# The head of a fused diffusion block: conditioning in columns, tokens turned before modulation

## The diff under test

The conditioning weight is loaded by rows, in eight pieces of 128 x 2048, and is the stationary operand: 16 products of two columns for each piece, which all add up in one bank as columns. The bias is loaded into columns with the small vectors. Latent tokens are loaded, normalised and turned one tile of 128 at a time, between the pieces, and stored unmodulated in `hT`. When scale and shift are there, modulation and split go over one feature tile (128 features, 1,024 tokens) after the other, and the first four units of the input product (`zm`: i and ff of head 0) follow tile by tile. The context is loaded last, turned behind three of these units, and has its products for i and ff in a bank of its own (`zc`). Two more pairs of split buffers serve the first two units. The preparation of head 0 starts before its last q product, and the gate products (`ga`) of head 0 are moved from head 1's levels to the front of head 0's.

```diff
-    steps += [("ada_cols", n) for n in range(4)] + [("ada_turn",)]
-    steps += [("norm_s", 0), ("norm_s", 1), ("norm_x", 0), ("norm_s", 2), ("norm_x", 1),
-              ("h_split", 1), ("norm_x", 2), ("h_split", 2), ("h_split", 0)]
+    steps += [("ada", k) for k in range(4)] + [("x_norm", 0), ("x_norm", 1), ("x_turn", 0), ("x_norm", 2), ("x_turn", 1)]
+    steps += [("ada", 4), ("x_norm", 3), ("x_turn", 2), ("x_norm", 4), ("x_turn", 3), ("x_norm", 5), ("x_turn", 4)]
+    steps += [("x_norm", 6), ("x_turn", 5), ("ada", 5), ("x_norm", 7), ("x_turn", 6), ("x_turn", 7), ("ada", 6), ("ada", 7)]
+    steps += [("modulate",), ("h_split",)]
...
-    steps += [("z", "i", 0, 0), ("z", "i", 0, 1)] + z_units(0)[:2] + [("v_turn", 0)] + z_units(0)[2:6]
-    steps += [("prepare", 0, part) for part in range(3)]
+    steps += [("zm", "i", 0, 0), ("zm", "ff", 0, 0), ("c_norm", 0), ("c_norm", 1), ("zm", "i", 0, 1), ("c_turn",)]
+    steps += [("zm", "ff", 0, 1), ("zc", "i"), ("zc", "ff"), ("z", "fb", 0, 0), ("z", "fb", 0, 1), ("z", "q", 0, 0)]
+    steps += [("prepare", 0, 0), ("z", "q", 0, 1), ("prepare", 0, 1), ("v_turn", 0), ("z", "ga", 0, 0), ("prepare", 0, 2)]
...
-        gate = [("z", "ga", h - 1, kh) for kh in range(2)] if h else []
-        steps += [("level", h, 0)] + ([("v_turn", h)] if h else []) + [("level", h, 1), fill[0]]
+        gate = [("z", "ga", h - 1, kh) for kh in range(2)] if h > 1 else []
+        steps += [("level", h, 0), ("v_turn", h) if h else ("z", "ga", 0, 1), ("level", h, 1), fill[0]]
...
+            for k in range(3):
+                load_ada(k)
+            load_x(0)
+            load_x(1)
+            load_ada(3)
+            load_x(2)
+            load_x(3)
+            load_ada(4)
+            for t in range(4, NT):
+                load_x(t)
+            for k in range(5, NK):
+                load_ada(k)
+            for i in range(Z_RAW):
+                load_z(i)
+            for t in range(NTC):
+                sp.dma_start(xbuf[NT + t], ctx_in[0, t * P:(t + 1) * P, :]).then_inc(d_x[NT + t], 16)
...
TensorE:
+                    for m in range(16):
+                        mm = nc.tensor.matmul(bank[:, 2 * m:2 * m + 2], ada_at[k][:, m * P:(m + 1) * P], csilu[:, :, k],
+                                              start=(k == 0 and m == 0), stop=(k == NK - 1 and m == 15))
...
ScalarE, h_split:
+                    for k, cut in h_parts():
+                        s, b = scale1[:, k, 0:1], shift1[:, k, 0:1]
+                        nc.scalar.activation(h_hi[:, k, cut], hT[:, k, cut], ACT.Identity, bias=b, scale=s).then_inc(h_hi_done, 1)
+                        if k % 2:
+                            nc.scalar.activation(hT[:, k, :], hT[:, k, :], ACT.Identity, bias=b, scale=s).then_inc(h_whole, 1)
+                        if k in (3, 5):
+                            split_z(2 + k // 5)
...
VectorE, h_split:
+                        if k % 2:
+                            dve.wait_ge(h_whole, k // 2 + 1)
+                        else:
+                            step(nc.vector.tensor_scalar(hT[:, k, cut], hT[:, k, cut], scale1[:, k, 0:1], shift1[:, k, 0:1],
+                                                         ALU.mult, ALU.add))
+                        nc.vector.tensor_tensor(h_lo[:, k, cut], hT[:, k, cut], h_hi[:, k, cut].bitcast(F32),
+                                                ALU.subtract).then_inc(h_lo_done, 1)
```

More of the change, by code:

```diff
@@ L49 @@
 COL = dict(q=0, ff=AW, fb=2 * AW, i=3 * AW, ga=4 * AW, zb=5 * AW, u=6 * AW, v=7 * AW, gate=8 * AW)
-SLOTS = 4
 BLK = NK * HALF
@@ L181, in build @@
     STEPS = schedule()
-    UNITS_Z = [st for st in STEPS if st[0] in ("z", "wide")]
+    UNITS_Z = [("z",) + st[1:] if st[0] == "zm" else st for st in STEPS if st[0] in ("z", "zm", "wide")]
     z_index = {st: i for i, st in enumerate(UNITS_Z)}
@@ L211, in build @@
         hcT = r_c[:].rearrange("p (k t) -> p k t", k=NK)
-        wslot = [r[:, s * BLK:(s + 1) * BLK].rearrange("p (k n) -> p k n", k=NK) for r in (r_w, r_v) for s in range(2)]
+        ada_at = [r_w[:, 2048 * i:2048 * (i + 1)] for i in range(4)] + [
+            r_b[:, 4096:6144], r_b[:, 6144:8192], r_v[:, 0:2048], r_v[:, 2048:4096]]
         V = [r_v[:, 1024 * i:1024 * (i + 1)].rearrange("p (t n) -> p t n", t=NT) for i in range(2)]
@@ L227, in build @@
                            A=r[:, 6144:7168].rearrange("p (c t) -> p c t", c=NT)))
[L229 to L232, removed]
+        xbuf = [r_a[:, D * t:D * (t + 1)] for t in range(NT)] + [r_b[:, D * t:D * (t + 1)] for t in range(NTC)]
         zb = r_b[:, 4096:8192].rearrange("p (t n) -> p t n", t=NT)
@@ L258, in build @@
         wz = place("wz", AT_V + 4096 + Z_RAW * PART, 2 * Z_PAIRS * PART, F32R)
-        wz_hi = [wz[:, 2 * u * PART:(2 * u + 1) * PART].rearrange("p (k n) -> p k n", k=4) for u in range(Z_PAIRS)]
-        wz_lo = [wz[:, (2 * u + 1) * PART:(2 * u + 2) * PART].rearrange("p (k n) -> p k n", k=4) for u in range(Z_PAIRS)]
+        wz_first = place("wz_first", AT_B + 2048, 4 * PART, F32R)
+        wz_two = [w[:, 2 * u * PART:2 * (u + 1) * PART].rearrange("p (s k n) -> p s k n", s=2, k=4)
+                  for w, n in ((wz_first, 2), (wz, Z_PAIRS)) for u in range(n)]
+        wz_hi, wz_lo = [w[:, 0] for w in wz_two], [w[:, 1] for w in wz_two]
         o_hi = place("o_hi", AT_W + 2 * BLK, H * T, F32R)[:].rearrange("p (k t) -> p k t", k=H)
@@ L278, in build @@
         half_pow = sb("half_pow", [P, 32])
-        small = sb("small", [16, P])
-        cols = sb("cols", [P, 16])
+        small = r_oa[0:32, 0:P]
+        cols = sb("cols", [P, 32])
         gate_add = sb("gate_add", [P, 8])
@@ L359, in build, with turn_stream, z_stream @@
         S2 = Psum(banks[6:8], sem("s_full"), dict(act=sem("s_drained_act"), dve=sem("s_drained_dve")))
+        def turn_stream(st):
+            return S2 if st[1] % 2 else L
+        def z_stream(name, h, j):
+            return S2 if j == 2 and h == 0 and name in ("i", "ff") else G
         def wide_stream(t):
@@ L365, in build @@
             k = st[0]
-            if k in ("small", "ada_cols", "ada_turn"):
+            if k == "small" or st == ("ada", 0):
                 G.plan(st, "dve")
-            elif k == "norm_x":
-                for kk in range(NK):
-                    G.plan(st + (kk,), "act" if kk % 2 else "dve")
+            elif k == "x_turn":
+                for j in range(2):
+                    turn_stream(st).plan(st + (j,), ("act", "dve")[j])
+            elif k == "c_turn":
+                for j in range(4):
+                    (L, S2)[j // 2].plan(st + (j,), "dve")
+            elif k == "zm":
+                if st[3] == 0:
+                    for j in range(2):
+                        G.plan(("zj",) + st[1:3] + (j,), "act")
+            elif k == "zc":
+                S2.plan(("zj", st[1], 0, 2), "act")
             elif k == "z":
@@ L418, in build @@
                     G.plan(st + (j,), "dve")
-        w_full = [sem(f"w_full{s}") for s in range(SLOTS)]
+        ada_full = [sem(f"ada_full{k}") for k in range(NK)]
         d_small, d_mod, d_row, d_late, d_mask, d_tab, d_ws = (sem(n) for n in ("d_small", "d_mod", "d_row", "d_late", "d_mask", "d_tab", "d_ws"))
-        d_x = [sem(f"d_x{g}") for g in range(3)]
+        d_x = [sem(f"d_tile{t}") for t in range(NT + NTC)]
         d_xre = [sem("d_xre0"), sem("d_xre1")]
@@ L463, in build @@
         f_out = [sem("f_out_pool"), sem("f_out_dve")]
-        d_fins = [sem(f"d_fin{t}") for t in range(NT)]
         def at(e, u):
@@ L485, in both, with pair_of, h_parts @@
             return cut.rearrange("p two (b g) -> p b two g", g=2 * m)[:, :, :, 0:m]
[L487 to L492, removed]
+        def pair_of(i):
+            return i if i < 2 else 2 + (i - 2) % Z_PAIRS
+        def h_parts():
+            return [(0, slice(0, HALF)), (0, slice(HALF, T))] + [(k, slice(0, T)) for k in range(1, NK)]
         def z_jobs(st):
@@ L497, in z_unit_used, with within @@
         def z_unit_used(i):
-            def within(st):
-                return st[3] == 0 if st[0] == "z" else st[2] < NK - 1
+            def within(n):
+                u = UNITS_Z[n]
+                return n >= 4 and (u[3] == 0 if u[0] == "z" else u[2] < NK - 1)
             st = UNITS_Z[i]
-            if within(st):
-                return z_used, sum(within(u) for u in UNITS_Z[:i + 1])
+            if i < 4:
+                return S2.filled(("zj", st[1], 0, 2))
+            if within(i):
+                return z_used, sum(within(n) for n in range(i + 1))
             return G.filled(z_jobs(st)[-1]) if st[0] == "z" else S2.filled(("wj", st[1], NT - 1))
@@ L536, in _, with load_ada, load_x, load_z @@
             sp.dma_start(craw[:, 1, :], c_ctx.rearrange("(p k) -> p k", k=NK)).then_inc(d_mod, 16)
[L537 to L553, removed]
+            def load_ada(k):
+                sp.dma_start(ada_at[k], ada_w[0, :, 0:2048].rearrange("(p k) n -> p k n", k=NK)[:, k, :]).then_inc(ada_full[k], 16)
```

(221 more changed lines are left out.)

85 lines of the change are left out of this document (14 added, 71 removed).

## The computation

```python
sh1, sc1, g1, sh2, sc2, g2 = jnp.split(silu(c) @ ada_w + ada_b, 6)       # ada_w is 1024 x 6144
csh1, csc1, *_ = jnp.split(silu(c_ctx) @ ada_w + ada_b, 6)
h_lat = rmsnorm(x,   norm_w[0]) * (1 + sc1)  + sh1                        # 1024 tokens x 1024 features
h_ctx = rmsnorm(ctx, norm_w[0]) * (1 + csc1) + csh1                       # 256 tokens
z = h_lat @ w_in                                                          # q, ff, fb, i, ga, zb, u, v, gates
s_f, s_b = context_states(h_ctx, w_in[:, :2048], ...)                     # q, ff, fb, i of the context
...                                                                       # HGRN2 scan, Fourier, spatial gating, merge
x = x + g1 * rmsnorm(y, norm_w[1])
x = x + g2 * rmsnorm(moe(rmsnorm(x, norm_w[2]) * (1 + sc2) + sh2), norm_w[3])
```

## Baseline

| what | value |
| --- | --- |
| median of three runs | 1869.72 us (1867.47 to 1870.45) |
| the profiled execution | 1868.76 us, its span 1866.9 us |
| granted TensorE clock, mean | 0.953 |
| TensorE busy | 1684.3 us, 90% of the span |
| VectorE busy | 1067.4 us, 57% |
| ScalarE busy | 784.9 us, 42% |
| GpSimd busy | 274.4 us, 15% |
| memory, mean over the span | 175 GB/s |

### Profiler output for the unedited kernel

One profiled execution on the slowest core, in us unless ns is written; L12 is line 12 of the kernel. 1 busy time (PEld: TensorE's weight loads), 2 busy tenths in 40 slices (PEclk: granted clock), 3 DMA queues, 4 the chain that ended last, 5 costly groups with the idle time before them and its releaser, 6 DMA issues.

```text
span 1866.9 us, 21517 instructions
## 1 busy us (share of the span) xinstructions
PE 1684.3 (90%) x8101; PEld 1388.5 (74%) x8101; DVE 1067.4 (57%) x1184; ACT 784.9 (42%) x949; POOL 274.4 (15%) x254
## 2 busy tenths in 40 slices
PE   6497999999999989999999989809999999999990
PEld 1486898988888678888787768707888888888870
DVE  1516545555522352245455455476898898898865
ACT  2532243343322331121121133326777777777752
POOL 0002202020000100001111110061222222221203
PEclk9698999999999999999999999858999999999995
DMA  8030101010113021223443523376999999999975
GB/s 314 28 115 18 31 26 29 24 35 23 35 40 105 4 64 48 72 90 105 127 130 108 163 93 112 132 256 246 397 389 398 399 389 398 394 391 398 392 288 191
DMA packets 152121, 326.47 MB, mean 175 GB/s; under 512 B 8930, under 2 KB 71026, under 8 KB 152050
## 3 DMA queue, kind: packets, MB, share of 16 engines
q1 hardware_dynamic: 147444, 308.74, 45.0%
q0 software_dynamic: 4608, 16.78, 3.6%
HBM read 300.32 MB, written 25.17 MB: 174 GB/s over the span
## 4 chain that ended last, share of the span: by engine, by line
PE 74%; DVE 12%; DMA 7%; ACT 3%; issue 2%; SPq 1%; POOL 1%; DVEq 0%; ACTq 0%; POOLq 0%
PE bank L969 9%; PE bank L967 9%; PE bank L968 9%; DMA r_v<-in_w_in 6%; PE bank L713 5%; PE bank L714 5%; PE bank L715 5%; PE bank L666 3%; PE bank L881 3%; PE bank L882 3%; PE bank L883 3%; DVE r_oa L1600 2%; PE bank L768 2%; PE bank L739 2%; PE bank L741 2%
## 5 line engine op out<-in xcount | busy, mean ns | idle before, releaser
L1693 DVE TENSOR_TENSOR w_lo<-r_w,w_hi 128x2048 fp32r<-128x2048 f32 x186 | 424.5, 2290 | 61.9 <-ACT w_hi L1279 61.9
L1279 ACT CAST w_hi<-r_w 128x2048 fp32r<-128x2048 f32 x186 | 356.1, 1915 | 88.6 <-PE bank L969 88.6
L967 PE MATMUL bank<-w_hi,m_x 128*128 128x512 f32 x512 | 206.3, 403 | 0.0
L969 PE MATMUL bank<-w_hi,m_x 128*128 128x512 f32 x512 | 201.2, 393 | 0.0
L968 PE MATMUL bank<-w_lo,m_x 128*128 128x512 f32 x512 | 200.7, 392 | 0.0
L1384 DVE TENSOR_TENSOR wm<-r_v,wm 128x512 fp32r<-128x512 f32 x72 | 59.5, 829 | 215.2 <-ACT wm L1052 215.1
L1052 ACT CAST wm<-r_v 128x512 fp32r<-128x512 f32 x72 | 43.5, 620 | 301.3 <-DMA r_v<-in_w_in 210.2
L713 PE MATMUL bank<-h_hi,wz 128*128 128x512 f32 x384 | 156.7, 408 | 9.5 <-DVE wz L1377 9.5
L881 PE MATMUL bank<-h_hi,wm 128*128 128x512 f32 x384 | 154.4, 402 | 10.8 <-ACT r_v L1226 5.7
L714 PE MATMUL bank<-h_lo,wz 128*128 128x512 f32 x384 | 152.3, 397 | 0.0
L715 PE MATMUL bank<-h_hi,wz 128*128 128x512 f32 x384 | 152.1, 396 | 0.0
(11 more groups left out here) (294 smaller groups left out, 3267.1 us busy)
## 6 DMA issues: line engine op xcount, KB each, us to landing
r_w<-in_exp_w SPq DMA_DIRECT2D x192, 1024.0 KB, 8.8
r_v<-in_w_in SPq DMA_DIRECT2D x112, 256.0 KB, 3.0
r_c<-in_ada_w SPq DMA_DIRECT2D x16, 1024.0 KB, 5.3
r_v<-in_w_branch SPq DMA_DIRECT2D x24, 256.0 KB, 6.2
r_w<-in_ada_w SPq DMA_DIRECT2D x2, 2048.0 KB, 11.3
r_v<-in_ada_w SPq DMA_DIRECT2D x2, 2048.0 KB, 19.7
moe<-r_w SPq DMA_DIRECT2D x8, 512.0 KB, 4.1
r_v<-in_x SPq DMA_DIRECT2D x8, 512.0 KB, 5.1
```

Source lines behind the costliest of these rows:

```text
L967: nc.tensor.matmul(bank[:], x_hi, whi[to][:, k, cut], start=first, stop=False)
L969: mm = nc.tensor.matmul(bank[:], x_lo, whi[to][:, k, cut], start=False, stop=last)
L1279: nc.scalar.copy(whi[slot(u)], raw[slot(u)]).then_inc(hi_done, 1)
L1693: nc.vector.tensor_tensor(wlo[slot(u)], raw[slot(u)], whi[slot(u)].bitcast(F32), ALU.subtract).then_inc(lo_done, 1)
```

## A guess before measuring

The prediction took one chain of conditioning, token turns and split to bound the first 86 us. Its terms, 39 - 5 + 4 + 2 = 40 us won, gave 1830 us, range 1820 to 1842.

## On the chip

About level: a run takes 0.34% less time than it did.

The changed kernel takes 1863.05 us, the median of 14 runs (1859.63 to 1866.44), against 1869.59 us before, also of 14 runs: a ratio of 0.9966, 95% interval 0.9957 to 0.9974. That is 6.5 us faster, outside the forecast range of 1820 to 1842 us, and about a sixth of the 40 us that were forecast. The profiled execution took 1859.63 us, its span 1857.8 us; it is the fastest of the 14, so a lead of 9 us in the traces answers to 6.5 us in the medians.

A forecast was written before the change was run, and what follows sets the result against it.

The forecast's parts named there:

- the price of the conditioning products: Start of the kernel: sixteen products, each loading a 128x128 weight for two columns, take 2 to 3.5 us.
- The turns were taken as hidden: Start of the kernel: norms and turns of the tokens go into the loading time, which ends near 38 us.
- Loading was over by 40 us: Conditioning weight and tokens, 12.6 MB, take 33 us at 380 GB/s; the last piece lands near 38 us.
- The first input product started 2.5 us behind scale and shift: After scale and shift at 42 to 45 us, it starts behind half a feature tile, near 46 us.
- Modulation and split of the eight feature tiles: After scale and shift, modulation on both engines: 1.8 to 2 us a feature tile, 15 us for eight.
- 5 lost to the pace of the tiles: Input product: while it follows the feature tiles it loses about 5 us against a free run.
- 4 and 2 won: About 4 us: cold start and context's split before input product go; 2 us: earlier level preparation, gate products in gap.
- The half clock for two-column products: Way to slower: half-clock products, and level stage without head 1's gate products waits on VectorE; 1875 us, chance of slower 0.015.

## Afterwards

### Why the prediction was wrong

The change was to bring the first input product 39 us forward, from 85.6 to 46 us, by doing the conditioning product and the turns of the tokens while weights and tokens stream in. It came 8.8 us forward, to 76.8 us, since scale and shift were there at 74 us and not at 42 to 45 us. The median fell by 6.5 us, from 1869.59 to 1863.05 us, where 40 us were forecast.

**The step that failed is the price of the conditioning products.** The prediction put sixteen of them, one piece of the conditioning weight, at 2 to 3.5 us, "nearly the landing time of a piece", from the 3.35 us that sixteen turns took before. The first four pieces took 6.9 us each (128 records in 27.4 us). Each of the 128 float32 products is two instructions in the trace (two records), each with a load of a full 128x128 weight, and a turn is one; so the row on turns, 3.35 us for sixteen, gives 0.21 us for each record and 0.42 us for a product, twice the upper price. The evidence was in the rows of before: the old form's 32 products of 512 columns are listed as 64, and the prediction took them for 64 products. At that pace the whole would be 256 x 0.21 = 54 us; it took 51.1 us, where the old form had taken 28.9 us for the same sum. The product ended at 73.9 us, 34 us after the loading.

**The main cause of the measured outcome is that column form.** With the conditioning product alone put back into rows (the two conditioning vectors as weight, 512 columns of the conditioning weight streaming), and everything else of the change kept, the kernel took 1840.0 us. That is 29.7 us below the kernel before, and 23.0 us below the changed kernel: of some 30 us that the rest of the change is worth, the column form takes 23 us back. With half of the column products left out it took 1836.4 us, 26.7 us less than the changed kernel, for 29.0 us of records fewer. The run with rows is still 10 us above the 1830 us forecast: its first input product started at 54.9 us and not at 46 us, as its products took 30.2 us and a group of 32 turns 8.0 us, part of it in waits for norms.

**Half rate is a part of that price.** Such a product streams two columns and loads 128. Where the same records ran at full rate they took 0.09 us each, not 0.21 us. Sixteen products would then take 2.9 us, inside the price, and all 128 of them 23 us, an estimate from 256 records of 0.09 us that no run shows for the whole. So it took both, two records for a product and the slow pace, to miss by so much. With two bf16 products of 256 columns whose results nobody reads (fillers) behind each conditioning product, and 24 of them as a dense start ahead of the first, the kernel took 1855.4 us, 7.7 us less than the changed kernel, with 280 products more. With the fillers behind the products alone, which ran at half rate from 8 to 50 us, it took 1885.7 us. With the dense start alone it took 1861.1 us, no clear change: 12 records started in the microsecond from 10 us, and 6 in the one from 13 us, when the clock had fallen to 0.50. The Trainium skill, "TensorE: Matmul & The Clock Gate", Part 1, says that the throttled state is the default and that activity releases it; these runs agree: without the dense start 30 records start from 8 to 14 us, 0.2 us each, and behind it 12 in the microsecond from 10 us. A TensorE busy without a gap also lost its clock here: from 41 to 44 us in the run with half of the products it went from 1.00 to 0.50 in the middle of a piece. The same page, "LDWEIGHTS (loading the stationary operand)", makes the time of a load a matter of its columns, 128 / 1.2 = 107 ns, as an estimate by that rule 27 us for 256 loads; the traces have 0.09 us a record at full rate and 0.21 us at half, so the rule was near the first and half of the second, and the measured time decides.

**The turns were taken as hidden, and were not.** With TensorE bound, the 64 turns of tokens add to the products instead of fitting beside the loading: two groups of sixteen took 3.5 us each in the changed kernel, against 1.9 us in the one with rows, where they ran at twice the pace.

The other steps held, or nearly. Loading was over by 40 us (38 forecast for the last piece). The first input product started 2.5 us behind scale and shift. Modulation and split of the eight feature tiles took 16.4 us (15 forecast). What followed the first input product was forecast at +1 us in all (5 lost to the pace of the tiles, 4 and 2 won) and came to about nothing: a lead of 8.8 us there and 9.1 us at the end of the span; no run separates the three. The half clock for two-column products had been named as a way to a slower kernel, with 1875 us and a chance of 0.015 for slower. Most of these products did run at it, but the kernel did not become slower.

### What to carry to other kernels

Count the records of a float32 product before pricing it, and price a product with a full weight and few columns by its weight load, not by its columns: here the narrow operand as weight and 512 columns streaming took 30 us, and 3 us of copies and turns, for what took 51 us with the wide operand as weight. That 51 us is the price at half rate; at the 0.09 us a record of full rate the estimate is 23 us, so the better form depends on the rate that the array holds. Work put under a stream of loads is free only while the engine's sum stays below the stream's time: 51 us of products and some 14 us of turns did not fit into 32 us of loading. Judge the rate of TensorE by the spacing of equal instructions, and not by the clock's reading alone, above all at the start of a trace.

### What the runs showed of the hardware

- Back to back, records with a 128x128 float32 weight and two columns take 0.21 us at clock 0.50 and 0.09 us at 1.00, and the clock fell from 1.00 to 0.50 during them, without an idle gap (41 to 44 us with half of the products left out).
- At the start of a trace the granted clock read 1.00 where the pace was that of 0.50: in the changed kernel 30 records in 14 to 20 us at 1.00, and 31 in 50 to 56 us at 0.50. In the run with the dense start, where 12 records started in the microsecond from 10 us, the fall to 0.50 is recorded.
- 280 products whose results nobody reads made the changed kernel 7.7 us faster: with them 70 records, half of them these products, started in the six microseconds from 14 us, where the changed kernel has 30.
